# A sample group's state update in a hybrid decoder: two fp32 products of 32 rows become two rounded products of 96 stacked rows

## The chip, the cores and the metric

One NeuronCore of one Trainium2 chip runs the whole program in one launch. The metric is the device time of one execution in microseconds, and the time of a kernel is the median over its runs.

## The reference

Two layers of a decoder step for a prompt (512 tokens) and a sample group (8 sequences of 4 tokens, 32 rows in all). Each layer has a token mixer (a gated short convolution beside a Mamba-2 state-space part) and a channel mixer. The change touches the part in which the state-space recurrence leaves a new state for each of the 8 sample sequences:

```python
cum = jnp.cumsum(dt * a.astype(f32).reshape(G, HG), axis=2)
xdt = x * dt[..., None]
to_end = jnp.exp(cum[:, :, -1:] - cum)
chunk_states = jnp.einsum('bcsgn,bcsghp->bcghpn', bm, xdt * to_end[..., None])
chunk_decay = jnp.exp(cum[:, :, -1])

def step(s, inp):
    st, dec = inp
    return s * dec[..., None, None] + st, s
```

For a sample sequence b and a group g of 8 heads, the new state is the old one times its decay plus the product of `bm` (4 tokens x 128 state columns) with `xdt * to_end` (4 tokens x 512 head features). There are 8 sequences and 2 groups in each of 2 layers.

## The kernel before

The token mixer of a layer runs after the input projection of its x/B/C part. It has 8 **units** (`KT` = 8, number i). Unit i handles one chunk of 128 prompt tokens for one group of heads, the state of one sample sequence (number i too, both groups), and four projection slabs of weights, since the projections of the mixer are spread between the units so that TensorE always has something to multiply.

A projection **slab** (`slab`, L1902) is 48 matmuls of 272 columns: 32 with the upper part of the weights (L1913, `whi`, against `h_hi` and `h_lo`) and 16 with the rest part (L1921, `wlo`). A weight slab comes by DMA into `raw`, ScalarE rounds it into `whi` (`hi`, L781), VectorE subtracts to get `wlo` (`lo`, L1184). This is how the kernel gets fp32-like accuracy from fp32r (rounded) products: a number is its rounded upper part plus a rounded rest, and upper x upper, rest x upper and upper x rest are added.

TensorE's order within a unit (`mix_unit`, L2074): slab A0, transposes of the chunk (L2084 to L2086), the product of the samples' C with the old sample state (L2093; it needs `S0`, the state of sequence i, which came by DMA), slabs A1 and B0, then the chunk's own products (L2105, which wait for `chunk_G` of VectorE, and L2106), then **the sample state's product** (L2108): for each group, `Bm` (32 rows x 128 columns, B of all 32 sample tokens with those of other sequences zeroed) against `xe_s` (32 rows x 512 columns). Group 0 lies on partitions 0 to 31, group 1 on 32 to 63. Both operands are fp32. Then slab B1.

VectorE's order in a unit (L1446 on): `wlo` of B0; `Bm` from `Bt_s` and the mask column of sequence i (L1454); copies out of PSUM (L1455 on); the decay matrix, whose last step L1469 signals `chunk_G`; the short convolution; `wlo` of B1 and of the next slab; then, behind `seq_pe` (given by L2108), the sample state: the decay (L1488) and the sum with the product (L1491). L1491 signals `seq_new`.

GpSimd (queue POOL) then stores the state of sequence i (L678), waits until it is written, and loads that of sequence i + 1 into the same buffer (L682), for which L2093 of the next unit waits. At the head of a unit GpSimd also computes `Ce` (L673), in the first unit as soon as VectorE has made the samples' decay matrix (`smp_G`, signalled by L1440).

Ahead of the units, once per layer, VectorE makes `xe_s` (L1435), `Bt_s` (L1437) and the samples' decay matrix (L1440); after the `smp_y` signal it copies the samples' own products (L1443, L1444) and enters the loop of units. The order on every engine is written by hand, and engines meet by semaphores only.

Of the kernel before, what the change touches and what calls it, by code (L numbers as in the profile page):

```python
# [18 lines left out]
ALU = mybir.AluOpType  # L19
ACT = mybir.ActivationFunctionType  # L20
F32 = mybir.dt.float32
F32R = mybir.dt.float32r
AX_X = mybir.AxisListType.X

P = 128
# [4 lines left out]
NS = NB * TS  # L30
# [3 lines left out]
HEADS, HD, NST = 16, 64, 128  # L34
GROUPS = 2
# [112 lines left out]
def hybrid_decoder(nc, xT, cT, pack, const, count, w_router, s_conva, s_convb, s_ssm, w_ada, w_xbc, w_mix, w_out, w_gu0, w_dn0, w_gu1,  # L148
# [5 lines left out]
    with ExitStack() as ctx:  # L154
        def sb(name, shape, dt=F32, where=ctx):
            return where.enter_context(nc.sbuf_tensor(name, shape, dt))
# [29 lines left out]
        with ExitStack() as over_wreg:  # L186
            hu2 = sb("hu2", [P, KT, CAP], F32R, over_wreg)
            hid2 = sb("hid2", [P, FT, CAP], F32R, over_wreg)
            sum2 = sb("sum2", [P, SEQ], F32, over_wreg)
            xu2 = sb("xu2", [P, D], F32, over_wreg)  # L190
            yu2 = sb("yu2", [P, D], F32, over_wreg)
        wreg = sb("wreg", [P, 6480])
# [102 lines left out]
        xe_s = view(wreg, 1024, GH * HD)  # L295
        dA_t = view(wreg, 1536, GH, NS)
        Bt_s = view(wreg, 2048, NST)
        Bm = view(wreg, 2304, NST)
# [5 lines left out]
        acc = view(wreg, 4131, T)  # L304
        gc_s = view(wreg, 4675, T)
# [317 lines left out]
        def _(pool):  # L623
# [13 lines left out]
            for g in range(GROUPS):  # L637
                for name, what, shift in (("tri_seq", "tri_seq", NS), ("same_seq", "same_seq", NS), ("in_seq", "in_seq", NB),
                                          ("of_seq", "in_seq", 0), ("tri_any", "tri_seq", 0)):
                    a, b = CONST[what]  # L640
                    to = PAIR[name][0] + g * shift
                    pool.dma_start(cst_pair[g * NS:(g + 1) * NS, to:to + b - a], const[0:NS, a:b]).then_inc(pair_in, 16)
            for L in range(DEPTH):
# [532 lines left out]
        def _(dve):  # L1176
# [165 lines left out]
            for L in range(DEPTH):  # L1342
# [42 lines left out]
                if L == 0:  # L1385
                    dve.wait_ge(pair_in, 16 * 5 * GROUPS)
                    dve.wait_ge(pair_zero, 1 + GROUPS)
# [36 lines left out]
                if L:  # L1424
# [16 lines left out]
                                ).then_inc(smp_G, 1)  # L1441
                dve.wait_ge(smp_y, L + 1)
# [3 lines left out]
                with dve.Fori(0, KT) as i:  # L1446
# [7 lines left out]
                    st.step(v.tensor_scalar(Bm[0:NGS], Bt_s[0:NGS], now, None, ALU.mult))  # L1454
# [444 lines left out]
        def _(pe):  # L1899
# [117 lines left out]
            for L in range(DEPTH):  # L2017
# [56 lines left out]
                def mix_unit(c, g, first_unit):  # L2074
# [32 lines left out]
                    for gg in range(GROUPS):  # L2107
                        ins = mm(ps[:, 4 + gg, :], Bm[gg * NS:(gg + 1) * NS], xe_s[gg * NS:(gg + 1) * NS], start=True, stop=True)  # L2108
# [328 lines left out]
```

## Time and profile before

| | |
|---|---|
| median of 3 runs | 2057.47 us |
| lowest and highest run | 2053.97 and 2065.43 us |
| span of the profiled execution | 2057.9 us |
| TensorE matmul busy | 1927.6 us (94%) |
| VectorE busy | 1233.8 us (60%) |
| ScalarE busy | 846.2 us (41%) |
| GpSimd busy | 218.7 us (11%) |
| units of layer 0 | about 151 to 399 us of the span |
| units of layer 1 | about 1058 to 1305 us of the span |

The profile lists only the span of the profiled execution as its own time. A busy share says how long an engine had something in it, not that it bounds the kernel; the chain of waits says that.

### The profile page before, as it was taken

What the parts mean: (1) busy time and instruction counts of PE and PEld (TensorE: products, weight loads), DVE (VectorE), ACT (ScalarE), POOL (GpSimd) and SP (SyncE); (2) the same over time, 40 slices, a digit from 0 to 9 for tenths busy, and PEclk for the clock granted to TensorE, in tenths of its full rate; (3) what the DMA queues carried; (4) which work ended last, traced back from release to release, by engine and by line L of the source; (5) the groups of instructions that cost most, each with busy time, mean ns of one, the idle gap of its engine ahead of it and who ended that gap; (6) DMA issues with size and microseconds to landing.
All of it is one profiled execution on the core that took longest, in us unless ns stands there. A gap on an engine that the chain in (4) does not pass through costs nothing.

```text
span 2057.9 us, 36163 instructions
## 1 busy us (share of the span) xinstructions
PE 1927.6 (94%) x13204; PEld 1716.4 (83%) x13204; DVE 1233.8 (60%) x1783; ACT 846.2 (41%) x1030; POOL 218.7 (11%) x317
## 2 busy tenths in 40 slices
PE   4999999999999999987999999996599999999994
PEld 3888998997999999986889989995487878888884
DVE  3677667645523232336776666656565566888886
ACT  4332222454422122234322222635355456777774
POOL 3101211200000000001102212100100000000020
PEclk8999999999999999997999999997699999999997
DMA  9642443354234333325624333423547567999994
GB/s 337 236 165 93 133 133 108 128 210 150 96 132 142 104 134 132 118 76 201 241 92 140 127 101 129 151 82 125 186 144 264 194 204 249 362 385 383 382 385 171
DMA packets 146670, 376.99 MB, mean 183 GB/s; under 512 B 9712, under 2 KB 47024, under 8 KB 146080
## 3 DMA queue, kind: packets, MB, share of 16 engines
q1 hardware_dynamic: 119824, 274.61, 38.8%
q0 software_dynamic: 26768, 101.28, 13.6%
q8 instruction: 55, 0.90, 0.2%
q14 instruction: 23, 0.19, 0.0%
HBM read 340.06 MB, written 35.80 MB: 183 GB/s over the span
## 4 chain that ended last, share of the span: by engine, by line
PE 85%; DVE 4%; issue 4%; DMA 3%; ACT 2%; POOL 1%; DVEq 0%; POOLq 0%; ACTq 0%; SPq 0%
PE ps L1913 35%; PE ps L1921 17%; PE ps L2235 17%; PE ps L2256 4%; PE ps L1956 2%; PE ps L2105 1%; DMA adaw<-w_ada 1%; PE ps L1966 1%; PE ps L1935 1%; PE ps L2108 1%; PE ps L2106 1%; PE ps L2093 1%; DMA rawr<-w_gu 1%; PE ps L1988 1%; POOL wreg L737 0%
## 5 line engine op out<-in xcount | busy, mean ns | idle before, releaser
L1913 PE MATMUL ps<-h_hi,whi 128*128 128x272 f32 x2304 | 485.2, 292 | 7.1 <-DVE h_lo L1236 7.1
L1913 PE MATMUL ps<-h_lo,whi 128*128 128x272 f32 x2304 | 479.1, 289 | 0.0
L1913 PEld LDWEIGHTS ps<-h_hi,whi 128*128 128x128 f32 x2304 | 363.5, 189 | 49.8 <-issue 29.5
L1746 DVE TENSOR_TENSOR wlr<-rawr,whr 128x2048 fp32r<-128x2048 f32 (+1 forms) x162 | 322.1, 1993 | 121.3 <-ACT whr L1041 117.7
L1184 DVE TENSOR_TENSOR wlo<-raw,whi 128x1024 fp32r<-128x1024 f32 (+1 forms) x180 | 229.3, 1274 | 255.2 <-ACT whi L781 252.7
L1913 PEld LDWEIGHTS ps<-h_lo,whi 128*128 128x128 f32 x2304 | 363.5, 189 | 0.0
L781 ACT CAST whi<-raw 128x1024 fp32r<-128x1024 f32 (+1 forms) x180 | 193.7, 1076 | 347.5 <-PE ps L1921 342.1
L1041 ACT CAST whr<-rawr 128x2048 fp32r<-128x2048 f32 (+1 forms) x162 | 269.1, 1667 | 155.6 <-PE ps L2256 87.6
L1921 PE MATMUL ps<-h_hi,wlo 128*128 128x272 f32 x2304 | 311.7, 288 | 0.0
L1921 PEld LDWEIGHTS ps<-h_hi,wlo 128*128 128x128 f32 x2304 | 297.9, 188 | 0.0
L2235 PE MATMUL ps<-whr,hu_hi 128*128 128x512 f32 (+1 forms) x432 | 168.3, 390 | 7.0 <-DVE yu L1810 4.5
L2235 PE MATMUL ps<-whr,hu_lo 128*128 128x512 f32 (+1 forms) x432 | 165.0, 382 | 0.0
L2235 PE MATMUL ps<-wlr,hu_hi 128*128 128x512 f32 (+1 forms) x432 | 162.9, 377 | 0.0
L2235 PEld LDWEIGHTS ps<-whr,hu_hi 128*128 128x128 f32 x432 | 82.6, 191 | 23.5 <-issue 8.7
L2235 PEld LDWEIGHTS ps<-whr,hu_lo 128*128 128x128 f32 x432 | 82.6, 191 | 16.6
L2235 PEld LDWEIGHTS ps<-wlr,hu_hi 128*128 128x128 f32 x432 | 82.7, 191 | 16.1
L1306 DVE SCALAR_TENSOR_TENSOR wreg<-wreg,par 128x512 f32<-128x512 f32 x104 | 78.3, 753 | 15.3 <-DVE wreg L1303 3.7
L2235 PE MATMUL ps<-whr,hid_r_hi 128*128 128x512 f32 x198 | 81.0, 409 | 2.1 <-DVE wlr L1746 2.1
L2235 PE MATMUL ps<-whr,hid_r_lo 128*128 128x512 f32 x198 | 78.6, 397 | 0.0
L2235 PE MATMUL ps<-wlr,hid_r_hi 128*128 128x512 f32 x198 | 78.5, 397 | 0.0
L1913 PE MATMUL ps<-hid_hi,whi 128*128 128x272 f32 x352 | 73.2, 290 | 0.0
L1913 PE MATMUL ps<-hid_lo,whi 128*128 128x272 f32 x352 | 73.0, 289 | 0.0
(411 smaller groups left out, 2683.2 us busy)
## 6 DMA issues: line engine op xcount, KB each, us to landing
rawr<-w_gu SPq DMA_DIRECT2D x90, 1024.0 KB, 9.7
adaw<-w_ada POOLq DMA_DIRECT2D x48, 1024.0 KB, 8.9
rawr<-w_dn SPq DMA_DIRECT2D x54, 768.0 KB, 9.5
raw<-w_mix SPq DMA_DIRECT2D x64, 512.0 KB, 3.4
raw<-w_gu SPq DMA_DIRECT2D x44, 512.0 KB, 3.3
raw<-w_out SPq DMA_DIRECT2D x32, 512.0 KB, 3.3
y_rows<-tables POOLq DMA_DIRECT2D x26, 512.0 KB, 2.9
raw<-w_xbc SPq DMA_DIRECT2D x24, 512.0 KB, 3.8
```

Of the source, the lines that this page charges most:

```text
L781: nc.scalar.copy(whi[:, s, 0:cols], src[:, 0:cols]).then_inc(hi_split, 1)
L1041: nc.scalar.copy(ring_group(whr, g).rearrange("p k s c -> p s k c"), raw_group(g)).then_inc(grp_rounded, 1)
L1184: v.tensor_tensor(wlo[:, s, 0:cols], src[:, 0:cols], whi[:, s, 0:cols].bitcast(F32), ALU.subtract).then_inc(lo_split, 1)
L1306: st.step(v.scalar_tensor_tensor(acc[:, 0:SEQ], a_p, w, acc[:, 0:SEQ], ALU.mult, ALU.add))
L1746: v.tensor_tensor(ring_group(wlr, g).rearrange("p k s c -> p s k c"), raw_group(g), ring_group(whr, g).bitcast(F32).rearrange("p k s c -> ...
L1913: mm(ps[:, 2 * s + half, 0:HALF], whi[:, s, k * P:(k + 1) * P], a[:, k, half * HALF:(half + 1) * HALF], start=(n < 2), stop=False)
L1921: ins = mm(ps[:, 2 * s + half, 0:HALF], wlo[:, s, k * P:(k + 1) * P], a_hi[:, k, half * HALF:(half + 1) * HALF], start=False, stop=(k == k ...
L1935: mm(ps[:, 2 * s + half, 0:HALF], whi[:, s, k * P:(k + 1) * P], a[:, k, half * HALF:(half + 1) * HALF], start=(k == 0 and a is h_hi), stop ...
L1956: ins = mm(ps[32 * r:32 * r + 32, mod_bank(M), :].rearrange("p (t c) -> p t c", t=SUPT), cond[:, k, :], at.rearrange("p (t c) -> p t c", t ...
L1966: ins = mm(to[:, half, :], ones, src(k)[:, half * HALF:(half + 1) * HALF], start=(n == 0), stop=(n == len(ks) - 1))
L2235: ins = mm(to, a[:, k, :], w[:, kk].rearrange("p s c -> p (s c)"), start=(k + m == 0), stop=(k == last and m == 2))
L2256: ins = mm(ps[:, over_bank(chunk), 0:ns * P], a[:, k, :], w, start=(k + m == 0), stop=(k == last and m == 1))
```

## The change

The operands of the sample state's product are stacked once per layer in fp32r. For group g, `xe_st[g]` has 96 rows x 512: the upper part of group g's `xe_s` in row block g and again in block 2, and the rest part in block 1 - g. `Bt_st` has, for each group, the upper part of `Bt_s` in blocks 0 and 1 and the rest part in block 2. One product over 96 rows then gives the three terms of the split at once. Once per layer VectorE does eight rounding copies and four subtractions for this, between L1440 and L1443. In each unit `Bm` is now made of 96 rows x 256 columns, and TensorE does two fp32r products of 96 rows in place of two fp32 products of 32 rows. One more small DMA brings a third copy of the mask `of_seq` at the start of the program. The other edits are places in SBUF.

```diff
+        with ExitStack() as over_states:
+            sb("beside_states", [P, 1024], F32, over_states)
+            xe_parts = sb("xe_parts", [P, GROUPS, GH * HD], F32R, over_states)
+            sb("beside_Bm", [P, GROUPS * NST], F32, over_states)
+            Bm = sb("Bm", [P, GROUPS, NST], F32R, over_states)
...
-        xe_s = view(wreg, 1024, GH * HD)
+        xe_st = [xe_parts[0:3 * NS, g, :] for g in range(GROUPS)]
...
-        Bt_s = view(wreg, 2048, NST)
-        Bm = view(wreg, 2304, NST)
+        Bt_st = view(wreg, 2048, GROUPS, NST)
...
+        xe_s = view(wreg, 4131, GH * HD)
+        Bt_s = view(wreg, 2304, NST)
...
+            pool.dma_start(cst_pair[GROUPS * NS:3 * NS, to:to + b - a], const[0:NS, a:b]).then_inc(pair_in, 16)
...
+                for g in range(GROUPS):
+                    of_g = slice(g * NS, (g + 1) * NS)
+                    x_st, B_st_g = xe_st[g], Bt_st[0:3 * NS, g, :].bitcast(F32R)
+                    for row in (g, 2):
+                        st.step(v.tensor_copy(x_st[row * NS:(row + 1) * NS], xe_s[of_g]))
+                    for row in (0, 1):
+                        st.step(v.tensor_copy(B_st_g[row * NS:(row + 1) * NS], Bt_s[of_g]))
+                st.settle()
+                for g in range(GROUPS):
+                    of_g = slice(g * NS, (g + 1) * NS)
+                    x_st, B_st_g = xe_st[g], Bt_st[0:3 * NS, g, :].bitcast(F32R)
+                    st.step(v.tensor_tensor(x_st[(1 - g) * NS:(2 - g) * NS], xe_s[of_g], x_st[of_g].bitcast(F32),
+                                            ALU.subtract))
+                    st.step(v.tensor_tensor(B_st_g[2 * NS:3 * NS], Bt_s[of_g], B_st_g[of_g].bitcast(F32), ALU.subtract))
+                st.settle()
...
-                    st.step(v.tensor_scalar(Bm[0:NGS], Bt_s[0:NGS], now, None, ALU.mult))
+                    st.step(v.tensor_scalar(Bm[0:3 * NS], Bt_st[0:3 * NS],
+                                            cst_pair[0:3 * NS, PAIR["of_seq"][0]:PAIR["of_seq"][1]][:, bass.ds(i, 1)], None,
+                                            ALU.mult))
...
-                        ins = mm(ps[:, 4 + gg, :], Bm[gg * NS:(gg + 1) * NS], xe_s[gg * NS:(gg + 1) * NS], start=True, stop=True)
+                        ins = mm(ps[:, 4 + gg, :], Bm[0:3 * NS, gg, :], xe_st[gg], start=True, stop=True)
```

VectorE, once per layer, from the samples' decay matrix to the entry of the loop of units. Of the kernel before:

```order
177 L1440 TENSOR_TENSOR tables<-tables,xreg 64x256
178 L1443 COPY wreg<-ps 128x128
179 L1444 COPY wreg<-ps 128x128
180 L1446 UNCONDITIONAL_BRANCH
181 L1446 ISA
182 L1184 TENSOR_TENSOR wlo<-raw,whi 128x1024
183 L1451 REGISTER_ALU
184 L1454 ISA
185 L1454 TENSOR_SCALAR wreg<-wreg,tables 64x128
```

The same stretch of the change, with what each instruction waits for (its line numbers are those of the changed kernel):

```order
178 L1449 TENSOR_TENSOR tables<-tables,xreg 64x256 [waits smp_act,dve_steps]
179 L1455 CAST xe_parts<-wreg 32x512 x2
180 L1457 CAST wreg<-wreg 32x128 x2
181 L1455 CAST xe_parts<-wreg 32x512 x2
182 L1457 CAST wreg<-wreg 32x128 x2
183 L1462 TENSOR_TENSOR xe_parts<-wreg,xe_parts 32x512 [waits dve_steps]
184 L1464 TENSOR_TENSOR wreg<-wreg 32x128
185 L1462 TENSOR_TENSOR xe_parts<-wreg,xe_parts 32x512
186 L1464 TENSOR_TENSOR wreg<-wreg 32x128
187 L1467 COPY wreg<-ps 128x128 [waits smp_y,dve_steps]
191 L1193 TENSOR_TENSOR wlo<-raw,whi 128x1024 [waits hi_split]
194 L1478 TENSOR_SCALAR Bm<-wreg,tables 96x256
```

Twelve instructions stand between the decay matrix and the copies behind `smp_y`, with two waits on VectorE's own counter. On TensorE the pair of products keeps its place, behind L2106 and ahead of slab B1.

## Rows read from the trace of the kernel before

**Rows 1.** The page's head and its chain by engine, whole program.
```profile
span 2057.9 us, 36163 instructions
PE 85%; DVE 4%; issue 4%; DMA 3%; ACT 2%; POOL 1%; DVEq 0%; POOLq 0%; ACTq 0%; SPq 0%
```

**Rows 2.** Chain of waits, unit 0 of layer 0: start us, us, what.
```profile
170.53 1.90 PE ps L2105 x32
172.43 1.05 PE ps L2106 x2
173.49 1.06 PE ps L2108 x4
...
187.56 0.99 PE ps L2093 x4
```

**Rows 3.** Timeline of TensorE, experts: start us, us, engine, line (fp32r products, 512 columns).
```profile
1509.94 0.40 PE L2235 MATMUL ps<-whr,hu_lo 128*128 128x512 f32 x1
1510.17 0.39 PE L2235 MATMUL ps<-whr,hu_hi 128*128 128x512 f32 x1
```

**Rows 4.** Timeline of VectorE, layer 0, entry of the units and unit 0.
```profile
156.16 0.42 DVE L1440 TENSOR_TENSOR tables<-tables,xreg 64x256 f32<-64x256 f32 x1
157.36 0.29 DVE L1443 COPY wreg<-ps 128x128 f32<-128x128 f32 x1 [0.79 <-PE ps L2070]
...
158.11 2.71 DVE L1184 TENSOR_TENSOR wlo<-raw,whi 128x1024 fp32r<-128x1024 f32 x1 [0.26 <-DVE wreg L1444]
160.74 0.27 DVE L1454 TENSOR_SCALAR wreg<-wreg,tables 64x128 f32<-64x128 f32 x1
...
161.99 0.67 DVE L1459 TENSOR_TENSOR xreg<-ps,wreg 128x512 f32<-128x512 f32 x1
162.59 0.67 DVE L1461 TENSOR_TENSOR xreg<-ps,wreg 128x512 f32<-128x512 f32 x1
...
166.25 1.23 DVE L1469 TENSOR_TENSOR xreg<-xreg 128x1024 f32<-128x1024 f32 x1 [1.13 <-ACT xreg L909]
...
168.73 0.49 DVE L1302 TENSOR_SCALAR wreg<-wreg,par 128x512 f32<-128x512 f32 x1 [0.15 <-DVE wreg L1294]
```

**Rows 5.** Timeline of GpSimd, first unit of each layer.
```profile
157.37 2.37 POOL L673 TENSOR_TENSOR xreg<-xreg,mix 128x1024 f32<-128x1024 f32 x1 [6.09 <-DVE tables L1440]
...
1063.04 2.36 POOL L673 TENSOR_TENSOR xreg<-xreg,mix 128x1024 f32<-128x1024 f32 x1 [4.79 <-DVE tables L1440]
```

**Rows 6.** Timeline of VectorE, layer 1, entry of the units.
```profile
1063.49 0.29 DVE L1443 COPY wreg<-ps 128x128 f32<-128x128 f32 x1 [0.80 <-PE ps L2070]
...
1064.24 2.25 DVE L1184 TENSOR_TENSOR wlo<-raw,whi 128x1024 fp32r<-128x1024 f32 x1 [0.26 <-DVE wreg L1444]
```

**Rows 7.** Timeline of VectorE and of GpSimd near 38 us.
```profile
38.02 0.43 DVE L1198 TENSOR_SCALAR coef<-mod 128x72 f32<-128x72 f32 x1
...
37.91 0.48 POOL L652 COPY usb<-mix 128x288 f32<-128x288 f32 x1
```

**Rows 8.** Timeline of GpSimd: the second state load after unit 0, layer 0.
```profile
183.13 0.54 POOL L682 DMA_DIRECT2D wreg<-s_ssm  x1 [0.17 <-issue]
```

**Rows 9.** Landings of L682's loads: the two after unit 0, layer 0; then all 32.
```profile
DMA to landing us min/median/max: 3.0/3.6/4.2
...
DMA to landing us min/median/max: 2.8/3.0/4.4
```

**Rows 10.** Timeline, layer 1: second load after unit 0; L2093 of units 1 and 2.
```profile
1088.87 0.54 POOL L682 DMA_DIRECT2D wreg<-s_ssm  x1 [0.17 <-issue]
...
1093.61 1.05 PE L2093 MATMUL ps<-wreg,mix 128*32 128x512 f32 x4
...
1124.45 1.05 PE L2093 MATMUL ps<-wreg,mix 128*32 128x512 f32 x4 [0.51 <-DMA wreg<-s_ssm]
```

**Rows 11.** Timeline, a later unit of layer 0: its two loads, then L2093.
```profile
242.28 1.18 POOL L682 DMA_DIRECT2D wreg<-s_ssm  x2 [3.02 <-DMA o_ss<-wreg]
...
248.02 1.05 PE L2093 MATMUL ps<-wreg,mix 128*32 128x512 f32 x4
```

More of the change, by code:

```diff
@@ L642, in _ @@
                     pool.dma_start(cst_pair[g * NS:(g + 1) * NS, to:to + b - a], const[0:NS, a:b]).then_inc(pair_in, 16)
+            a, b = CONST["in_seq"]
+            to = PAIR["of_seq"][0]
+            pool.dma_start(cst_pair[GROUPS * NS:3 * NS, to:to + b - a], const[0:NS, a:b]).then_inc(pair_in, 16)
             for L in range(DEPTH):
@@ L1385, in _ @@
                 if L == 0:
-                    dve.wait_ge(pair_in, 16 * 5 * GROUPS)
+                    dve.wait_ge(pair_in, 16 * (5 * GROUPS + 1))
                     dve.wait_ge(pair_zero, 1 + GROUPS)
```

## Prediction

> **What bounds the kernel now.** I read the page's head and chain first, then the chain of waits inside a unit, then the timelines of VectorE and GpSimd beside it, and last the loads of the sample state. The chain runs through TensorE for 85% of the span [rows 1], so the first question about any TensorE work is whether it lies on that chain. The product in question does: in unit 0 of layer 0 the chain goes L2105, L2106, L2108 without a gap, and the pair of products at L2108 takes 1.06 us of it [rows 2]. The other units repeat this. The second question is what else ends a unit. L2093 needs the next sequence's state, and that makes a long round: VectorE adds the product (L1491), GpSimd stores the state, waits, and loads the next. I call the time between the landing of that load and L2093 the **slack**. For unit 1 of layer 0 the second load is issued at 183.13 us [rows 8] and lands 3.0 to 4.2 us later [rows 9], so at 186.1 to 187.3, and TensorE comes to L2093 at 187.56 [rows 2]: the slack is 0.3 to 1.4 us, and I take 0.6, since loads of that unit landed slower than the median of all. For unit 1 of layer 1 it is 1093.61 - (1088.87 + 3.0) = 1.7 us [rows 9, 10]. A later unit has 248.02 - (242.28 + 0.65 + 3.0) = 2.1 us, with 0.65 us between the two issues (1.18 - 0.54) [rows 8, 9, 11], and one unit had none and waited 0.51 us [rows 10]. So TensorE bounds the units, but a second chain through VectorE, GpSimd and two DMAs runs close behind it.
>
> **The change, part by part.**
>
> *TensorE, each unit.* Two fp32 products of 32 rows and 512 columns go: 1.06 us [rows 2]. Two fp32r products of 96 rows and 512 columns come. The nearest row is a 128-row fp32r product of 512 columns, which starts 0.23 us after the one before it [rows 3], so the pair takes 0.46 us. The bounds are 0.46 us and, if fp32r brought nothing, two whole fp32 products like L2106, 1.05 us each, 2.1 us in all [rows 2]. I take 0.46: the type is the same as in the near row, and only the rows of the array differ. The saving is 1.06 - 0.46 = 0.6 us in each unit, 16 units, 9.6 us at most. Here the rows also show what the change gives up: two products of 32 rows at L2108 take 1.06 us, no longer than the single fp32 product L2106 with 1.05 us, so they run side by side [rows 2]. The Trainium skill says that small products run concurrently when their rows lie in distinct row groups (TensorE: Matmul & The Clock Gate, Part 3, packing small matmuls). By that rule the stacked products, which share three row groups, must run one after the other; this trace agrees for the old pair, and the 0.46 us above already counts the new ones in series.
>
> *VectorE, once per layer.* Between L1440 and L1443 come four rounding copies of 512 columns, four of 128, two subtractions of 512 and two of 128, and two waits on its own counter. For a copy of 512 I take the one-source L1302, 0.49 us; for one of 128, L1454, 0.27; for a subtraction of 512, L1461, 0.67; of 128, 0.27 again. Consecutive ones overlap by 0.07 us, since L1459 is 0.67 us long and L1461 starts 0.60 after it. A wait on its own counter costs 0.15 us, as ahead of L1302 [rows 4]. So the block is 4 x 0.42 + 4 x 0.20 + 2 x 0.60 + 2 x 0.20 + 2 x 0.15 = 4.4 us. The upper bound takes a copy of 512 like a two-source operation (0.67) and no overlap: 4 x 0.67 + 4 x 0.27 + 2 x 0.67 + 2 x 0.27 + 0.3 = 5.9 us. The lower one leaves out the waits: 4.1.
>
> What of it is hidden? VectorE idled 0.79 us before L1443 (0.80 in layer 1) [rows 4, 6]; the block fills that. Then there is GpSimd's L673, which L1440 releases: 157.37 to 159.74 [rows 5]. L1184 starts at 158.11 and takes 2.71 us beside it, and in layer 1 it starts at 1064.24 and takes 2.25 [rows 4, 6]. The overlaps with L673 are 1.63 and 1.16 us, and the two durations differ by the same 0.46 us: the two-source L1184 stands still while L673 runs. After the change the block stands in that place. One-source operations seem to be held up too: L1198 took 0.43 us for 72 columns beside a GpSimd copy, nearly what L1302 needs for 512 [rows 4, 7]. So I take it that the block stands still for all of L673 (2.37 us), where L1184 stood for 1.63 and 1.16. The delay of VectorE at L1454 is then 4.4 - 0.79 + (2.37 - 1.63) = 4.35 us in layer 0 and 4.4 - 0.80 + (2.36 - 1.16) = 4.8 us in layer 1.
>
> *What is late next.* Everything behind L1454 on VectorE in unit 0. L1469 ended at 166.25 + 1.23 = 167.5 us and TensorE asked for it (L2105) at 170.53 [rows 2, 4]. It comes at 171.8, so TensorE idles some 1.3 us there. L1491 is late by the whole delay, so the store and the load of the state are, and L2093 of unit 1 comes when the load lands, whatever TensorE saved or lost before. It is late by delay minus slack, plus 0.1 us for the wider `Bm` (below): 4.35 + 0.1 - 0.6 = 3.85 us in layer 0 and 4.8 + 0.1 - 1.7 = 3.2 us in layer 1. The saving of unit 0 and the 1.3 us are both swallowed in this. From unit 1 on the saving counts: the loop's chain starts afresh at L2093, VectorE had slack, and a slack of 2.1 us less 0.6 for the faster TensorE still holds.
>
> *`Bm`, each unit.* 96 x 256 in place of 64 x 128: 0.27 us becomes something below the 0.49 of 512 columns [rows 4]; I take 0.37. It lies beside TensorE's slabs and costs only where the state is waited for, the 0.1 us above.
>
> *The small DMA at the start and the moved buffers.* The DMA is one more in a row of ten on GpSimd's queue, for data that VectorE uses some slabs later; work of the first projections hides it. Without that cover it would cost one issue on GpSimd, 0.5 us like L682's [rows 8]. The moved buffers add no instruction and no wait: the scratch that `xe_s` now shares (`acc`) is not written again before the convolution of unit 0, which is behind the block on the same engine.
>
> *The sum.* 3.85 + 3.2 for the two first units, minus 7 x 0.6 in each layer (8.4), minus some 0.3 us of the 0.51 us that one unit waited [rows 10], since TensorE comes later to it: -1.65 us. The span is 2057.9, so 2056.2 against it. The median of the runs is 0.4 us below the span: **2055.8 us**.
>
> **The rivals.**
>
> *B, the block slips past GpSimd.* The copies don't stand still beside L673, and L1184 then has GpSimd behind it. The delay is 4.4 - 0.79 - 1.63 = 2.0 us in layer 0 and 4.4 - 0.80 - 1.16 = 2.45 in layer 1. The first units lose 1.5 + 0.85, the sum is 2.35 - 8.4 - 0.3 = -6.35: 2051.1 us. For it: the copies read one source, and a single row speaks for a stall of those.
>
> *E, all of it hidden.* Were the state's load to come early enough anyway, 16 x 0.6 = 9.6 us: 2047.9. The slacks above speak against it.
>
> *C, slower: the block is longer than what 14 units save.* The place is the same, VectorE's entry into the loop and the state of sequence 1. With the block at its upper bound of 5.9 us both first units lose 1.5 us more, and the sum is -1.65 + 3.1 = +1.4: 2058.9 us. It decides from a block of 4.4 + 0.8 = 5.2 us on. For it: operations that start on other partitions each time are nowhere in these rows, and the rounding may cost the copies their speed. The Trainium skill has a rule that points there: a Vector instruction whose first partition quadrant differs from the last one's starts only when all earlier ones have finished (VectorE: DVE Perf Modes, two Vector instructions with no wait between them). By that rule, with the full 0.49, 0.27 and 0.67 us, the block is 5.2 us and the time is 2057.5, no change at all. No row here shows such a sequence of quadrants.
>
> *D, the product doesn't do what it says.* If the stacked pair ran as slowly as fp32 in series, 2.1 us, each unit would lose 1.05 instead of gaining 0.6: 14 x 1.05 + 7.05 = 21.8 us, so 2079. It decides from 0.53 us a product on. Rows 3 speak against it: the experts' fp32r products of that width take 0.23 us.
>
> **How the numbers follow.** The forecast has 0.5, B 0.22, C 0.15, E 0.06, D 0.03, and 0.04 is for what I don't see. All but D lie within 0.5% of 2057.5, which is about what a measurement of this kernel can tell from no change (2047.2 to 2067.8). Faster by more than that takes E with a little help, or B with cheaper products than I count: 0.10. Slower takes D or a wait that comes back in every unit: 0.05. The rest is 0.85. The range goes from E's neighbourhood, 2048.5, over B and the forecast to C with a margin for the runs' own spread, 2061.5.
>
> **What would show it.** Right: the two stacked products 0.45 to 0.5 us together on the chain; twelve new VectorE instructions that end about 7 us after L1440 in layer 0; `Ce` beside them; TensorE waiting over 1 us at the chunk's products of unit 0, and 2.5 to 3 us for the state's load at the old L2093 of unit 1 in both layers; later units 29.6 to 29.7 us apart in place of 30.3. Wrong: no wait for the state in unit 1 (then B or E), a block above 5.2 us of work (C), products over 0.5 us each (D), or new waits for the state in most units.

## The result, and the profile after

The changed kernel takes 2067.24 us (median of 6 runs, 2063.37 to 2070.14) against 2056.39 for the kernel before (6 runs, 2053.97 to 2065.43): the ratio is 1.0045, with a 95% interval of 1.003 to 1.0059. It is slower by some 11 us where the forecast was a gain of under 2, and 5.7 us above the top of the range. The profiled execution is the fastest of its six (2063.37 us, a span of 2061.8), so its trace shows less than the whole loss: it spans 3.9 us more than the trace of before. The changed kernel itself was run in this one job only.

The page's head and the chain by engine and line:

```profile
span 2061.8 us, 36126 instructions
PE 1910.5 (93%) x13172; PEld 1713.9 (83%) x13172; DVE 1254.3 (61%) x1807; ACT 846.1 (41%) x1030; POOL 214.3 (10%) x318
...
PE 76%; DVE 7%; issue 6%; DMA 5%; ACT 3%; POOL 1%; DVEq 1%; POOLq 0%; ACTq 0%; SPq 0%
```

TensorE is busy 17 us less than before and still the kernel is longer; its share of the chain fell from 85% [rows 1] to 76%, and VectorE, DMA and issue took it over. So the reader looks for waits of TensorE. The view of waits for TensorE (in all, times, longest), those lines that belong to the units:

```profile
PE ps L2110 <- POOL raw L678: 7.7, 3, 4.0
PE ps L2119 <- DMA wreg<-s_ssm: 6.3, 6, 1.3
PE ps L2131 <- DVE xreg L1495: 3.5, 2, 1.8
```

Before, the only line of these three kinds was one wait of 0.51 us [rows 10]. L2119 is the old L2093, L2131 the old L2105, L2110 the old L2084 (the transposes of the chunk that GpSimd copies at L677 and L678), L2132 and L2134 the old L2106 and L2108.

The chain of waits, a later unit of layer 0, shows that the product itself did what was forecast:

```profile
206.25 1.90 PE ps L2131 x32
208.14 1.05 PE ps L2132 x2
209.20 0.47 PE ps L2134 x2
209.66 4.03 PE ps L1939 x32
```

The pair takes 0.47 us in place of 1.06 [rows 2], and the first half slab behind it 4.03 us; behind the old pair the chain of before has `204.81 4.22 PE ps L1913 x32`. So a unit saves 0.59 + 0.19 = 0.78 us, a little more than the 0.6 forecast.

Now the entry of layer 0 on VectorE (timeline: start, us):

```profile
155.28 0.42 DVE L1449 TENSOR_TENSOR tables<-tables,xreg 64x256 f32<-64x256 f32 x1
155.62 0.86 DVE L1455 CAST xe_parts<-wreg 32x512 fp32r<-32x512 f32 x2
156.51 2.67 DVE L1457 CAST wreg<-wreg 32x128 fp32r<-32x128 f32 x2
159.21 0.87 DVE L1455 CAST xe_parts<-wreg 32x512 fp32r<-32x512 f32 x2
160.11 0.46 DVE L1457 CAST wreg<-wreg 32x128 fp32r<-32x128 f32 x2
160.61 0.68 DVE L1462 TENSOR_TENSOR xe_parts<-wreg,xe_parts 32x512 fp32r<-32x512 f32 x1
161.32 0.28 DVE L1464 TENSOR_TENSOR wreg<-wreg 32x128 fp32r<-32x128 f32 x1
...
162.67 0.29 DVE L1467 COPY wreg<-ps 128x128 f32<-128x128 f32 x1
...
163.41 1.22 DVE L1193 TENSOR_TENSOR wlo<-raw,whi 128x1024 fp32r<-128x1024 f32 x1 [0.26 <-DVE wreg L1468]
164.55 0.34 DVE L1478 TENSOR_SCALAR Bm<-wreg,tables 96x256 fp32r<-96x256 f32 x1
```

From the first cast to L1467 are 7.05 us. Two casts of 32x128 took 2.67 us where the same two later took 0.46: they stood still for 2.21 us beside `Ce`. Without that the block is 4.84 us. `Bm` comes 164.55 - 155.28 = 9.27 us after the decay matrix; before it was 160.74 - 156.16 = 4.58 [rows 4]. VectorE is late by 4.7 us, against 4.35 forecast.

What followed on GpSimd and TensorE (timelines of the two, unit 0 to unit 1):

```profile
156.49 2.36 POOL L682 TENSOR_TENSOR xreg<-xreg,mix 128x1024 f32<-128x1024 f32 x1 [6.12 <-DVE tables L1449]
182.77 1.29 POOL L687 DMA_DIRECT2D o_ss<-wreg  x2 [23.92 <-DVE wreg L1517]
186.56 1.17 POOL L691 DMA_DIRECT2D wreg<-s_ssm  x2 [2.50 <-DMA o_ss<-wreg]
188.00 1.99 POOL L677 COPY raw<-mix 128x128 f32 x4 [0.26 <-issue]
189.93 0.29 POOL L678 COPY raw<-mix 128x128 f32 x1
```

```profile
190.28 0.66 PE L2110 MATMUL ps<-cst,raw 128*128 128x128 f32 x4 [3.33 <-POOL raw L678]
190.77 0.27 PE L2111 MATMUL ps<-cst,raw 128*128 128x128 f32 x1
190.88 0.39 PE L2112 MATMUL ps<-mix,raw 128*128 128x128 f32 x2
191.36 1.86 PE L2119 MATMUL ps<-wreg,mix 128*32 128x512 f32 x4
```

The state's store, its landing and the next load stand in GpSimd's queue **ahead of the copies of the next chunk**. So TensorE did not wait at the state, where I had looked, but three lines earlier, at the transposes, 3.33 us (4.00 in layer 1). The state was hardly earlier, though: its second load was issued at 187.2 us and landed 4.0 us later, at 191.2, just ahead of L2119. In layer 1 it was issued at 1098.1 and landed 4.4 us later, at 1102.5, again just ahead. So two waits of about the same length lay side by side here, and the trace names the one that ended first in TensorE's order.

L2119 then took 1.86 us in place of 1.05, and there is no wait in it: the granted TensorE clock had fallen. The view by stretches (us; PE busy; granted clock as a share of full speed; DMA share; GB/s), the chain in the changed kernel and in the kernel before, and the same place in layer 1:

```profile
190.00:191.00 1.00, 0.72 (x7) 1.00 0.56 184
192.00:193.00 1.00, 1.00 (x4) 0.50 0.66 262
```

```profile
193.22 5.00 PE ps L1939 x32
```

```profile
188.55 4.22 PE ps L1913 x32
```

```profile
1100.76 1.12 PE L2110 MATMUL ps<-cst,raw 128*128 128x128 f32 x4 [4.00 <-POOL raw L678]
...
1102.63 1.92 PE L2119 MATMUL ps<-wreg,mix 128*32 128x512 f32 x4
```

The granted clock is 0.50, the lower of its two levels (1.2 in place of 2.4 GHz), from about 191.5 to 194.9 us in layer 0, where TensorE had stood idle for 3.33 us and then worked for 1.2, and from about 1099.4 to 1106.2 us in layer 1, where it fell within the idle 4.00 us. In unit 1 of the kernel before it is 1.00 throughout, and in all later units of both traces too. At the low clock the state's product takes 0.8 us more and the half slab behind it 5.00 in place of 4.22, and in layer 1 the transposes take 0.8 us more as well. This is a cost of the idle time that comes on top of it, and the prediction has no term for it.

Last, the later units. TensorE's timeline, the state's product of four units of layer 0:

```profile
222.42 1.05 PE L2119 MATMUL ps<-wreg,mix 128*32 128x512 f32 x4
252.96 1.05 PE L2119 MATMUL ps<-wreg,mix 128*32 128x512 f32 x4 [0.98 <-DMA wreg<-s_ssm]
283.88 1.05 PE L2119 MATMUL ps<-wreg,mix 128*32 128x512 f32 x4 [1.05 <-DMA wreg<-s_ssm]
314.32 1.05 PE L2119 MATMUL ps<-wreg,mix 128*32 128x512 f32 x4 [0.90 <-DMA wreg<-s_ssm]
```

These units are 30.54, 30.92 and 30.44 us long, no shorter than before (30.27), although each has 0.78 us less to multiply. VectorE and GpSimd in the unit that starts at 283.88:

```profile
283.36 1.23 DVE L1193 TENSOR_TENSOR wlo<-raw,whi 128x1024 fp32r<-128x1024 f32 x1 [4.70 <-ACT whi L790]
285.09 2.16 DVE L1478 TENSOR_SCALAR Bm<-wreg,tables 96x256 fp32r<-96x256 f32 x1 [0.51 <-PE ps L2119]
287.17 0.28 DVE L1481 COPY xreg<-ps 128x128 f32<-128x128 f32 x1
```

```profile
284.71 2.40 POOL L682 TENSOR_TENSOR xreg<-xreg,mix 128x1024 f32<-128x1024 f32 x1 [2.93 <-ACT xreg L916]
```

`Bm` waits for L2119. In every later unit of the trace of before it started 0.20 us (layer 0) or 0.05 us (layer 1) ahead of GpSimd's `Ce` and took 0.27 us. Here TensorE had waited for the state, `Bm` starts 0.38 us behind `Ce`, and takes 2.16 us: it ends when `Ce` ends. VectorE's chain and the next state's store are then late, and the next unit may wait again. Five units of this trace have it, with `Bm` at 2.54, 2.16, 1.84, 2.31 and 2.02 us. I call this **the trap**. It does not hold for certain: of the four of these units that have a next one in their layer, three are followed by a wait and one is not (1164.83, then 1194.30). A page of the Trainium skill (SBUF — State Buffer, who interferes with whom) states that GpSimd and VectorE share one pair of ports, that copies, casts and one-source multiplications can need it, and that who starts first keeps it for its whole instruction. The rows agree that casts and the one-source `Bm` stand still beside GpSimd's operation, and mostly that the first one keeps its speed; the `Bm` at 254.17 us started 0.01 us ahead of `Ce` and stood still all the same. That the cause is a shared pair of ports no row shows.

The account, from the start of one state's product to the start of the next (L2119, L2093), both layers together, after less before:

| | before | after | difference | forecast |
|---|---|---|---|---|
| first interval (unit 0 to 1) | 30.28 + 30.27 | 35.02 + 36.47 | +10.9 | +7.05 |
| second interval (unit 1 to 2) | 30.25 + 30.84 | 31.06 + 31.13 | +1.1 | -1.5 |
| the ten later ones | 302.7 | 302.4 | -0.3 | -6.0 |
| last unit, up to the turning of the samples' output | 29.49 + 29.49 | 28.72 + 28.70 | -1.6 | -1.2 |

The second interval still belongs to the entry: the changed kernel waits for no state in it, an undisturbed unit of this trace takes 29.48 us, and what is over, 1.6 us in each layer, is the product and the half slab at the low clock. The sum is +10.2 us, and the medians are 10.85 apart. The spans of the two traces differ by 3.9 us only: outside the units the changed kernel's trace is 6.3 us shorter. The greater part of this, 4.8 us, lies behind the last unit of layer 1, where the traces of all these kernels that keep TensorE's order scatter by as much (776.5 to 782.1 us from the last state's product to the end, with these two traces at the ends). I read it as scatter; nothing of the change lies there.

### The profile page after: what moved, and what is told of

Same layout as the page of the kernel before. It is cut to its first block, busy times and chain, and to the rows that moved or that the text cites. A ratio compares the mean times of both kernels' runs of the same rounds, so it can differ in the third digit from the quotient of the medians.

```text
span 2061.8 us, 36126 instructions
## 1 busy us (share of the span) xinstructions
PE 1910.5 (93%) x13172; PEld 1713.9 (83%) x13172; DVE 1254.3 (61%) x1807; ACT 846.1 (41%) x1030; POOL 214.3 (10%) x318
## 4 chain that ended last, share of the span: by engine, by line
PE 76%; DVE 7%; issue 6%; DMA 5%; ACT 3%; POOL 1%; DVEq 1%; POOLq 0%; ACTq 0%; SPq 0%
PE ps L1939 31%; PE ps L2261 17%; PE ps L1947 15%; PE ps L2282 4%; PE ps L1982 1%; DMA o_ss<-wreg 1%; DMA wreg<-s_ssm 1%; DMA adaw<-w_ada 1%; PE ps L1992 1%; PE ps L1961 1%; PE ps L2131 1%; PE ps L2119 1%; DMA rawr<-w_gu 1%; PE ps L2014 1%; ACT whi L790 1%
## 5 line engine op out<-in xcount | busy, mean ns | idle before, releaser
L2261 PEld LDWEIGHTS ps<-wlr,hu_hi 128*128 128x128 f32 x432 | 81.9, 190 | 15.9
```

What stands on the lines that cost most here:

```text
L2261: ins = mm(to, a[:, k, :], w[:, kk].rearrange("p s c -> p (s c)"), start=(k + m == 0), stop=(k == last and m == 2))
```

## The experiments

Theory 1 after the first reading: the entry is too expensive (VectorE's block, then GpSimd's queue), and the later units would give the whole saving. Theory 2: the later units lose it by themselves, because a faster TensorE meets a state that is late. The first four kernels put them apart. Jobs (the runs made together) ran on different chips; the kernel before was run beside each, with medians of 2055.9 to 2058.2 us.

**e1, the block alone.** The kernel before, and the twelve operations and two waits of the block on VectorE, writing to free places; the product stays as before.

```diff
+                for g in range(GROUPS):
+                    for row in (g, 2):
+                        st.step(v.tensor_copy(x_st[row * NS:(row + 1) * NS], xe_s[of_g]))
...
                 dve.wait_ge(smp_y, L + 1)
```

> The kernel before, with the twelve VectorE instructions of the change at their place and the products left as two fp32 ones (the stacks are made and not read). Theory 1 (the entry): the block delays the state of sequence 1 and that is the whole loss, about 5.5 us in layer 0 and 7 us in layer 1, as in the changed kernel's unit 1. It expects 2056.5 + 12 = 2068 us and the later units 30.27 us apart. Theory 2 (the loop): the loss comes from the faster TensorE that meets state loads which now collide with slab loads; the block alone then costs 4 us or less, 2060, and the waits of the later units are absent here.

Measured: 2067.2 us (2064.6 to 2075.2), ratio 1.0042 [1.0026, 1.0059]. The block alone gives the whole loss, which theory 2 by itself (2060 at most) does not. Its trace has 7.5 us of waits for the copies, 3.4 for the state and 3.4 for the chunk's group, and three `Bm` of 1.9 to 2.5 us in layer 1 (this trace is of the slowest of its six runs), though that is the old, small `Bm`. So the trap is not a matter of the new operand's size.

**e2, the product alone.** The changed kernel without the block. The stacks are zeroed by two memsets in idle time, so the new sample states leave the product out.

```diff
-                for g in range(GROUPS):
...
+                st.step(v.memset(xe_parts[0:3 * NS].bitcast(F32), 0.0))
+                st.step(v.memset(Bt_st[0:3 * NS], 0.0))
                 dve.wait_ge(smp_pe, L + 1)
```

> The changed kernel without its twelve VectorE instructions: the stacks are filled with zeros by two memsets in an idle time of VectorE ahead of the samples' transposes, so the new sample states leave the product out. Theory 1: no late state at the entry, all of the saving stays: 2056.5 - 9.6 = 2047 us, units 29.66 us apart. Theory 2: later units wait about 1 us each for the state all the same, 2053 to 2056.

Measured: 2060.4 us (2056.4 to 2066.5), ratio 1.0009 [0.9998, 1.002]. A pure saving on TensorE gains nothing. In its trace (of the slowest of ten runs) TensorE waits for the state 13 times, 15.9 us in all, and all but three of the 16 `Bm` take 1.5 to 2.5 us. Theory 2 stands for the later units, where theory 1 falls; e1 shows that the entry has its own part.

**e3, GpSimd's copies ahead.** The changed kernel; GpSimd copies the next chunk before it waits for the store of the state.

```diff
+                    if not last:
+                        stage(i + 1)
                     for g in range(GROUPS):
                         pool.wait_ge(seq_out[g], i * 16 + (16 + 16 * NB * L))
```

> The changed kernel with GpSimd's copies for the next unit's transposes (staging) moved ahead of its wait for the state's store. If the transposes of unit 1 wait only because the copies stand in the queue behind the state loads, those waits (7.7 us in all) go, but L2119 behind them still waits for the state: the gain is the 1 us of transposes per layer and the 0.3 us waits, 2 to 3 us in all, 2064.5. If the staging itself was the bound, the gain is 7 us, 2060.

Measured: 2066.9 us (2063.0 to 2073.3), ratio 1.0047 [1.0024, 1.007]. The waits for the copies are gone and come back at the state: 17.1 us in 9. The first interval is 35.30 and 35.29 us, where it was 35.02 and 36.47: the queue behind the state's loads made TensorE wait, but without it TensorE waits about as long for the state itself. The granted clock falls here too (192 to 195 us).

**e4 and e15, the state's update ahead of the slab's subtraction** on VectorE, run twice.

```diff
-                    lo(mB + 1, 0, SLAB)
 
                     dve.wait_ge(seq_pe, i + (KT * L + 1))
...
+                    lo(mB + 1, 0, SLAB)
```

> The changed kernel with VectorE's state update moved ahead of one slab's rest part (1.15 us). Each state comes 1.15 us earlier. If the state's round (VectorE, store, load) is the second bound of the units, the waits of later units (5.8 us) nearly vanish and the first units lose 1.15 us less each: 2067 - 8 = 2059 us. If the waits are made by collisions of the loads with slab loads, the slab load moves too and the waits stay: over 2064.

> The changed kernel with the state's update ahead of the slab's subtraction, again, beside the next one and with more rounds: the first time it gave 2057.5 us, with 3.6 us of waits for the state. If that is what the edit does, 2056 to 2059 again; if where the slab's and the state's loads fall together differs from run to run, it may be 2060 to 2063.

Measured: first 2057.5 us (10 runs, 2053.6 to 2068.9; ratio 1.0 [0.9981, 1.002]), then on another chip 2066.7 (6 runs, 2063.9 to 2071.2; ratio 1.0046 [1.003, 1.0061]). The traces have 3.6 us in 4 waits for the state and 11.3 in 9. The same program falls in or out of the trap and of the transfers, and a difference of 9 us between jobs says nothing by itself. From here on I compare within one job.

**e7 and e20, `Bm` ahead of the wait**, on the product alone (e2), to test the trap: `Bm` needs nothing of L2119, and its operands are there long before.

```diff
-                    dve.wait_ge(chunk_pe, i + (KT * L + 2))
-
                     now = pair_con("of_seq")[:, bass.ds(i, 1)]
                     st.step(v.tensor_scalar(Bm[0:3 * NS], Bt_st[0:3 * NS],
...
+                    dve.wait_ge(chunk_pe, i + (KT * L + 2))
```

> The kernel with the new product alone (2060.4 us), with one more edit: the multiplication that makes the masked right factor (96x256) stands ahead of VectorE's wait for TensorE's state product instead of behind it; nothing else moves. Reading to be tested (the trap): when TensorE has once waited for the state, this one-source operation starts after GpSimd's 128x1024 subtraction instead of 0.2 us ahead of it, stands still for it (1.5 to 2.5 us in place of 0.35), makes the chunk's chain and so the next state late, and the next unit waits again. By it the operation takes 0.3 to 0.4 us in every unit, the waits of TensorE for the state fall from 13 to at most 4, later units stand 29.5 us apart, and the time is 2047 to 2052. Rival (the transfers alone keep the state late: the slab's 512 KB now run beside the state's loads, whatever VectorE does): the waits stay, and the time is 2057 to 2061.

Measured: 2052.8 us, ratio 0.9971 [0.9957, 0.9984], just above what the trap's reading gave, with 5 waits where at most 4 were expected and no `Bm` over 0.35 us. After e15 I ran both sides again on one chip, e2 as e19:

> The new product alone again (new states leave the product out), beside the next one on one chip: 2060.4 us the first time. The trap's reading: 2057 to 2062, with most units late and the masked factor at 1.5 to 2.5 us in them. If the first result was one chip's scatter of transfers, as that of the state's update turned out to be: anything from 2050 to 2066.

> The same with the masked factor ahead of VectorE's wait: 2052.8 us the first time, on another chip. The trap's reading: 5 us or more below the run beside it, and no factor over 0.5 us in the trace. If the difference of 7.6 us was between chips: within 2 us of the run beside it.

Measured side by side: 2060.5 (12 runs, 2057.4 to 2067.6; ratio 1.0018 [1.0006, 1.0031]) and 2050.9 (6 runs, 2049.6 to 2054.7; ratio 0.9967 [0.9954, 0.9979]). The intervals lie apart; moving one operation of 0.34 us gives 9.6 us. The same unit in both, VectorE's timeline of e19 and then of e20:

```profile
309.77 1.94 DVE L1465 TENSOR_SCALAR Bm<-wreg,tables 96x256 fp32r<-96x256 f32 x1 [0.71 <-PE ps L2106]
311.63 0.28 DVE L1468 COPY xreg<-ps 128x128 f32<-128x128 f32 x1
```

```profile
307.86 0.34 DVE L1463 TENSOR_SCALAR Bm<-wreg,tables 96x256 fp32r<-96x256 f32 x1
308.67 0.29 DVE L1468 COPY xreg<-ps 128x128 f32<-128x128 f32 x1 [0.46 <-PE ps L2106]
```

In e20 TensorE waited for the state here too (1.71 us), but what stands behind the wait now reads PSUM and runs beside `Ce` at its full speed, and the next unit has no wait. TensorE's waits for the state, e19 and then e20:

```profile
PE ps L2106 <- DMA wreg<-s_ssm: 13.7, 12, 1.6
```

```profile
PE ps L2106 <- DMA wreg<-s_ssm: 6.2, 6, 1.7
```

In e20 the waits are half as many. The six that are left stand behind loads and stores that land late, so both rival readings had a part. And the edit moved both at once: the state's loads land in 3.9 us in e19 and in 3.0 us in e20 (median), and it was the same between e2 and e7 (4.0 and 3.0). In layer 0 of e19, where five units in a row wait, the slower load of each pair lands in 3.9, 3.4, 4.6, 4.2, 4.4, 4.6 and 4.7 us. So a late unit can be kept late in two ways, by the `Bm` that stands still and by a load that now lands more slowly. The 9.6 us are the worth of both together; no run holds them apart.

**e8, e9, e10, e16.** The same edit on the changed kernel, on the kernel before, and on the changed kernel together with that of e4 (e10, again as e16).

> The changed kernel with the same edit. The trap's reading: what the entry costs stays (about 3.5 us of waits for the group's product and 7 us for the copies that stand behind the state's loads, in all), but no operation of 96x256 lasts over 0.5 us, later units stand 29.5 us apart from unit 2 on, and the time falls from 2067 to 2056 to 2061. The rival (transfers alone): 2064 to 2067.

> Control: the kernel before with the same edit (there the operation is 64x128). It never stood beside GpSimd's subtraction in the trace, so the trap's reading expects no change: 2056 to 2058, units 30.26 us apart, and at most the odd late unit gone. If the 0.27 us of the operation itself lay on the path that sets a unit's end, 14 units would give 3.8 us (2053 to 2054).

> The changed kernel with both edits that bring the state forward: the state's update ahead of the slab's subtraction (alone 2057.5 us) and the masked factor ahead of the wait. The trap's reading: of the 3.6 us that TensorE still waited for the state with the first edit alone, up to 2 go, and the time is 2053 to 2057; the entry's 7.7 us of waits for the copies and the group's product stay. If the two edits remove the same waits, it stays at 2057.

> The same with the masked factor ahead of VectorE's wait, again: the first time 2063.3 us, 6 us above the kernel without that second edit, although no trap was left in its trace; its 9.2 us of waits for the state came from loads that land late. If the second edit does harm by moving VectorE's chain against the loads, 4 to 6 us above the run beside it again; if that was the scatter of the transfers, within 2 us of it.

Measured, e8: 2061.1, ratio 1.0013 [1.0001, 1.0026]; against e1 and the changed kernel that is some 6 us, but across chips. e9: 2055.3, ratio 0.9992 [0.9976, 1.0007], no change, as expected of a kernel that is hardly ever in the trap. e10: 2063.3, ratio 1.0019 [1.0004, 1.0034], a miss; e16: 2064.4, ratio 1.0035 [1.0021, 1.0049], beside e15 with 2066.7. e8 lies at the upper end of what was expected (2056 to 2061), with no `Bm` over 0.38 us, but 4 waits for the state are left, 5.1 us. Side by side the second edit does no harm (2.4 us better, the intervals overlap), and e4's first figure was the odd one. Moving the state's round forward does not make the later units safe: in e16's trace one `Bm` stood still (2.43 us, unit 1 of layer 1), but there are still 7 waits, 7.2 us, for the state.

**e11, the state's product late.** If the trouble is that TensorE meets the state with too little slack, whatever delays it, then slack should end it. The product with the old state moves behind the unit's first half slab, and VectorE's use of it behind the chunk's last multiplication.

```diff
-                    for gg in range(GROUPS):
-                        pe.wait_ge(seq_in[gg], i * 16 + (16 + 16 * (NB + 1) * L))
...
-                    ins.then_inc(chunk_pe, 1)
                     slab(mA, 1, KT, h_hi, h_lo)
+                    for gg in range(GROUPS):
+                        pe.wait_ge(seq_in[gg], i * 16 + (16 + 16 * (NB + 1) * L))
...
+                    ins.then_inc(state_y, 1)
```

> The changed kernel, and TensorE's product of the state with the samples' C stands behind the unit's first half slab (some 6 us later), VectorE's operation that adds it to the output behind the chunk's last multiplication; the chunk's chain no longer waits for the state. If the time of the changed kernel is lost by units that wait for the state (waits, and the masked factor late by them), both go: units from the third on stand 29.5 us apart, the entry keeps its waits for the group's product (1.75 us a layer) and for the copies behind the state's loads (3 to 4 us a layer), and the time falls from 2067 to 2050 to 2056. If the contention of transfers costs through something else (slabs late to VectorE and TensorE), it stays above 2059.

Measured: 2056.8 us (10 runs, 2050.7 to 2058.5), ratio 0.9994 [0.9984, 1.0004]. Every wait for the state is gone and all intervals from unit 1 on are 29.47 to 29.57 us. What is left is the entry: 6.9 us of waits for the copies, and a first interval of 34.70 and 34.71 us. So e3 takes away one of the two waits at the entry and this run the other, and neither shortens the first interval by more than 2 us, as the other wait is about as long.

**e12, e13, e17: both edits**, the state's product late and GpSimd's copies early (e3's edit), on the changed kernel (e12, again as e17) and on the kernel before (e13).

> The same with GpSimd's copies for the next chunk ahead of its waits for the stored state. Alone on the changed kernel this edit gave nothing (2066.9), as the waits came back at the state; here the state is no longer waited for, so the copies' 7 us go as well: 2042 to 2049, faster than both kernels. If another queue takes the wait again, no faster than the run beside it.

> Control: both edits on the kernel before, in which TensorE waited for the state once for 0.5 us and for the copies never: no change, 2055 to 2058, units 30.26 us apart. What e12 gains over this one is then the change's own: 7 saved intervals of 0.8 us and one of 0.6 in each layer less 1.75 us of entry, so 7 to 9 us.

> The version with the state's product late and GpSimd's copies early, again with more rounds, for its interval against the kernel before: 2045 to 2048, ratio 0.995; and no scatter by transfers, units 29.5 us apart again.

Measured, e12: 2046.3 us (4 runs, 2043.7 to 2048.4), ratio 0.9949 [0.9933, 0.9966]; e17: 2046.0 (6 runs, 2041.2 to 2049.0), ratio 0.9938 [0.9924, 0.9952]. e13: 2055.4 (10 runs, 2052.5 to 2058.6), ratio 0.9996 [0.9985, 1.0007]. TensorE's timeline, three units of e12:

```profile
252.72 1.05 PE L2129 MATMUL ps<-wreg,mix 128*32 128x512 f32 x4
282.20 1.05 PE L2129 MATMUL ps<-wreg,mix 128*32 128x512 f32 x4
311.68 1.05 PE L2129 MATMUL ps<-wreg,mix 128*32 128x512 f32 x4
```

and of e13:

```profile
253.36 1.05 PE L2103 MATMUL ps<-wreg,mix 128*32 128x512 f32 x4
283.62 1.05 PE L2103 MATMUL ps<-wreg,mix 128*32 128x512 f32 x4
313.88 1.05 PE L2103 MATMUL ps<-wreg,mix 128*32 128x512 f32 x4
```

29.48 against 30.26 us, 0.78 us a unit, with no wait on either side. e12 was 9.1 us below e13 in the same job, where 16 units of 0.78 less the 1.4 us wait that the entry of layer 0 keeps make 11.1. This is the change's own worth, and the same two edits are worth nothing on the kernel before. The first interval of e12 is 30.96 us in layer 0 and 29.48 in layer 1, and at unit 1 the granted clock does not fall. e12 beats both kernels.

**e14 and e18, what the block costs then.** e12 without the block (the new states leave the product out), first alone, then beside e17.

> The new product alone (its stacked operands only zeroed once, so the samples' new states leave the product out), with the state's product late and GpSimd's copies early. What the block of twelve operations costs where no unit waits for the state and no copy stands behind a load: in the version with the block (2046.3 us) the trace shows one wait that it makes, 1.5 us for the chunk's group in layer 0. So 2044 to 2046, 0 to 2 us below it. If the block costs more than its visible wait (as it did in the changed kernel, 14 us), 2040 or less.

> The same without the block of twelve operations (so the new states leave the product out), beside it on one chip: the block's whole price where nothing waits for the state. By the trace 1.5 us (the chunk's group in layer 0); the medians of two jobs were 3.4 us apart. 1.5 to 3.5 us below the run beside it.

Measured: 2043.0 us (4 runs, ratio 0.9947 [0.9927, 0.9968]), then 2047.1 (6 runs, ratio 0.9942 [0.993, 0.9954]) beside e17's 2046.0. e18 is a miss: 1.5 to 3.5 us below e17 was expected. The traces do show a price, a wait of 1.4 us at the entry of layer 0 in e12 and of both layers in e17, and none in e14 and e18; it is smaller than what these medians can tell, since e14 and e18, one program on one chip, are 4.1 us apart. The block alone cost some 9.5 us on the kernel before (e1, 2067.2 against 2057.7).

## Why the prediction was wrong

- **TensorE's saving** was right: 0.47 us for the pair (0.46 forecast), and 0.19 us more in the slab behind it, which the prediction did not have. Rival D is out.
- **The block** was nearly right: 4.84 us without its stall (4.4 forecast) and 2.21 us of standing still (2.37 forecast). The casts started 0.45 us apart where I had let them overlap to 0.42. The Trainium skill's rule in rival C, that an operation on another quadrant waits for all earlier ones to finish (VectorE: DVE Perf Modes, two Vector instructions with no wait between them), agrees: casts and subtractions stood 0.02 to 0.05 us apart and never overlapped, where operations on one quadrant overlap by 0.07 [rows 4]. Its point of decision, 5.2 us of work, was not reached, so C was not what happened: slower came true by another way.
- **TensorE's wait at the chunk's products of unit 0** was forecast at 1.3 us and took 1.75. It was taken to be swallowed by the wait at the state, and was, in this sense: both lie in the first interval.
- **The first interval** was forecast 3.85 + 3.2 = 7.05 us longer and came out 4.74 + 6.20 = 10.9 longer. VectorE was late by 4.7 us in layer 0 and 5.1 in layer 1, 0.3 and 0.2 more than forecast with its 0.1 for `Bm`. The rest is the round of the state. In layer 0 the slack was 0.2 us and not 0.6. In layer 1 GpSimd waited 3.58 us for the store where it had waited 2.33, and the load landed in 4.4 us where 3.0 was taken. GpSimd's copies, which stand behind the loads in its queue, are where TensorE stood, but they are not the reason: e3 without them has the same first interval.
- **The clock** was left out. The prediction takes an idle TensorE to cost its idle time. With the idle time at unit 1 the granted clock was 0.50 for 3.4 and 6.8 us, and the second interval came out 1.1 us longer in place of 1.5 shorter.
- **The step that failed** is the sentence "From unit 1 on the saving counts: the loop's chain starts afresh at L2093, VectorE had slack, and a slack of 2.1 us less 0.6 for the faster TensorE still holds", and with it the one on `Bm`, which "lies beside TensorE's slabs and costs only where the state is waited for, the 0.1 us above". Of the 11.8 us between the forecast and the account, the ten later intervals have 5.7 (-6.0 forecast, -0.3 measured), the first interval has 3.9 and the second 2.6; the last unit gives 0.4 back. Two things were wrong in the step. The slack was taken from one landing at the median of 3.0 us, while the same loads landed in up to 4.4 us already before [rows 9]; in the changed kernel they land in up to 4.8, and in e2's first unit GpSimd waited 3.92 us for the store and the second load behind it took 4.66. And a late unit was taken to cost its wait once. It can cost it again, as `Bm` then falls behind `Ce` and grows from 0.34 us to about 2, and the loads land more slowly (e19 against e20, 9.6 us for both).
- **Rivals.** The other end of my list (E, all hidden) is what the change would give with the slack restored: 2046 us measured for e12, 2047.9 worked out. That these are so close is in part luck: E has 0.6 us a unit and no entry, and e12 has 0.78 us a unit less 1.4. My text even named the sign, "or new waits for the state in most units", and gave it no price; in the changed kernel it is 6 units of 16, in e2 it is 13.
- What stays open: why a state load lands in 2.9 us in one unit and 3.9 to 4.7 in another. In the slow ones that I looked at the slab's load of 512 KB from SyncE's queue is issued within some 0.8 us of the state's loads (278.83 beside 279.16 in the changed kernel, against 274.69 beside 272.45 before), and I read it as contention, which is not shown: no experiment held the slab's load apart, and one pair with the slab's load 0.7 us behind it (218.1 and 218.82) landed in 3.0 us. Open too is why the clock fell with the idle time in the changed kernel and not in layer 0 of e11, where TensorE stood idle 3.3 us at the same transposes.

## What to carry to other kernels

A saving on the bounding engine is worth nothing where a second chain of about the same length comes round through other engines and DMAs: measure the slack of that chain over all units and with the slowest landing, not the median, and walk down every queue that a late step stands in, including what is queued behind its waits. Where two waits of about the same length lie side by side, taking one away shows nothing (e3, e11), and only both together give the time back (e12). An idle TensorE can cost more than the idle time, so read the granted clock beside each wait. Look for operations whose speed depends on who starts first; where one sits right behind a wait, a single late unit can keep later ones late. The cure here was not a faster chain but slack, a consumer moved 6 us down its own engine's order; a control on the kernel before shows whether such an edit is worth something by itself or only releases what the change had saved.

## What the hardware showed that I had not expected

- The standing still is sharp. `Bm` takes 0.34 us when it starts 0.20 or even 0.04 us ahead of GpSimd's 128x1024 operation, and 2.54 us when it starts 0.01 ahead. When VectorE has the start, GpSimd's own operation takes 2.38 to 2.59 us, where it takes 2.34 to 2.40 beside a `Bm` that stands still or is not there.
- VectorE operations that read PSUM (128x128, 64x512, 128x512) run at 0.27, 0.73 and 0.67 us beside the same GpSimd operation, as long as without it.
- The half slab behind an fp32 pair of 32 rows took 4.22 us and behind an fp32r pair of 96 rows 4.03: part of what a product costs shows only in the work behind it.
- With an idle time of 3.33 and of 4.00 us TensorE's granted clock was at half for 3.4 and 6.8 us: the product of the state took 1.86 and 1.92 us in place of 1.05, and the half slab 5.00 in place of 4.22.
- One unchanged program gave medians of 2057.5 and 2066.7 us on two chips, while the version with slack gave 2046.3 and 2046.0. A chip alone does not explain such a gap: e14 and e18, also one program, gave 2043.0 and 2047.1 on the same chip.
